# The compression of a sparse-attention layer: its operands written straight into SBUF, its chain run inside the projection phase

## The chip, the cores and the metric

The kernel runs on all 8 cores of one Trainium2 chip, each core on its own 256 of the 2048 tokens. Its time is the device time of the slowest core in microseconds (us). Every core recomputes the keys and values of all 2048 tokens, so no core talks to another.

## The reference, cut to what matters

One decoder layer: a combined projection, then three mixers (retention, a short convolution, native sparse attention), an output projection and an MLP. The change touches only how the sparse attention gets its *compressed* keys and values:

```
z = einsum('bsd,de->bse', rms_norm(x) , w_in)         # n_kc, n_vc: 128 columns each, 2 groups of 64
win_idx = arange(127)[:, None] * 16 + arange(32)      # windows of 32 tokens, one every 16
def compress(t, pe, w1, w2):
    blocks = kv_heads(t)[:, win_idx] + pe
    flat = blocks... reshape(b, n_cmp, G, 32 * 64)
    return silu(flat @ w1) @ w2                       # 2048 -> 64, silu, 64 -> 64
k_cmp = rms_norm(compress(k_c, pe_k, w1_k, w2_k), k_gain)
v_cmp = compress(v_c, pe_v, w1_v, w2_v)
p_cmp = masked_softmax(q @ k_cmp)                     # its sums choose the blocks of the selected branch
```

The window branch, the retention and the selected branch stand beside it and use other columns of z.

## The kernel before, in words

The program is three blocks, one after the other, each with its own stream per engine; all engines meet between two blocks: `projection_phase`, `mixers_phase`, output phase.

**Projection.** The tokens come in 8 chunks of 256. Products with fp32 accuracy are three products of halves that were split into a high and a low part: `x_hi`, `x_lo` and `hi`, `lo` of a weight block. Per chunk TensorE (PE) makes `kv(n)` (the columns that the compression needs, into `kv_ps`), `keys(n)`, `ret(t)` and the retention state. VectorE (DVE) takes `kv_ps` in `take_kv` (L636, two instructions a chunk) into `kv_out`, and SyncE stores that to the DRAM tensor `kv_scratch` (L314). After the 8 chunks come the 13 *fills* of the table `FILLS`: products for this core's own tokens over 8 more weight blocks, block `NKEY + b` for fill `(b, ...)`. A weight block goes through a short pipeline: DMA, `w_high` (ScalarE, ACT, L446, two halves), `w_low` (L571 on DVE for one half, L372 on GpSimd, POOL, for the other), then PE's `wait_w`. There are only two slots for a block, so `slot_free` lets `w_high(b)` start only when the last fill of block b-2 is done. ACT and DVE also take the fills out of PSUM (`take_own`, `take_window`, `take_conv`), and after fill 4 PE transposes the window keys (L867), which ACT copies out (L554, L555). Each engine runs its stream in the written order.

**The compression.** At the end of the projection SyncE loads `kv_scratch` back, transposed into windows `kvT_0`, `kvT_1`, and the weights `w1` (L907 to L918). In the mixers the pieces of `COMPRESSION` run: "first" (PE, L1649, 16 matmuls of 272 columns, 32 records in the trace), "later half" (ACT, L1340), "bias" (DVE, L1436, L1441), "exp" (ACT, L1335), "silu" (DVE, L1447 to L1449), "second" (PE, L1657), "squares" (DVE), a root (POOL, L1313, L1314), "normalise" (DVE), "pack" (PE, L1663), "keys" (DVE, L1470, L1471).

**The mixers.** `Plan` makes one list of steps, and every engine's stream follows it. It begins with the queries: squares (ACT, L1352), sums (DVE, L1504), root (POOL, L1283), normalise (DVE, L1511, L1512), high part (ACT, L1360), low part (DVE, L1518), 16 transposes (PE, L1676), eight copies out (ACT, L1373, L1374). PE's first other work is the retention's `fill qq` and `fill kz` (L1694) and the window's maxima (L1737, L1743), after which `row` (L1770) opens the window's scores.

Of the kernel before, what the change touches and what calls it, by code (L numbers as in the profile page):

```python
# [7 lines left out]
ALU = mybir.AluOpType  # L8
ACT = mybir.ActivationFunctionType
# [44 lines left out]
RAW_END = 30 * 1024  # L54
# [35 lines left out]
class Kept:  # L90


    def __init__(self, m, S, ident, conv_y):
# [17 lines left out]
        self.v_w = m.sb("v_w", [P, WIN_SLOTS, GROUPS, VROWS])  # L111
        self.ret_kv = m.sb("ret_kv", [P, OWN_TILES, 2 * RW])
# [12 lines left out]
def projection_phase(nc, a, kept, shared, windows, kv_scratch):  # L125
# [15 lines left out]
    with ExitStack() as stack:  # L141
        m = Space(nc, stack, "proj")
        ident = kept.ident
        x_raw, x_nat, kv_out, decayed, _, r1, r2, w_raw = shared

        w_late = m.sb("w_late", [P, 2, HK, WB])
        m.sb("tail_rest", [P, kept.tail_rest - KT * WB])
# [26 lines left out]
        kw_raw = flat[:, 0:WH * HEAD].rearrange("p (h d) -> p h d", d=HEAD)  # L174
        kw_sq = flat[:, WH * HEAD:2 * WH * HEAD].rearrange("p (h d) -> p h d", d=HEAD)
        kw_normed = flat[:, 2 * WH * HEAD:3 * WH * HEAD].rearrange("p (h d) -> p h d", d=HEAD)
# [7 lines left out]
        turn_ps = m.ps("turn", [P, BANK])  # L184

# [24 lines left out]
        kv_stored = m.sems("kv_stored", 2)  # L210
# [5 lines left out]
        state_used = m.sem("state_used")  # L216
        k_ssq_done = m.sem("k_ssq_done")
# [56 lines left out]
        def _(sp):  # L274
# [55 lines left out]
            for n in range(NC):  # L330
# [7 lines left out]
                if n >= 1:  # L338
                    store_kv(n - 1)
                if n == NC - 2:  # L340
                    load_w(NKEY)
            store_kv(NC - 1)
# [11 lines left out]
            windows.load_weights(sp, a)  # L354
            for b in range(2):
                sp.wait_ge(kv_stored[b], 16 * NC // 2)


            sp.wait_ge(k_turned, NC + 1)
            sp.wait_ge(state_used, PREFIX_TILES)  # L360
            for j in range(windows.KINDS):
                windows.load_kv(sp, a, kv_scratch, j)
            sp.wait_ge(tables_in, 16 * (2 * OWN_TILES + 2))

        @block.gpsimd
        def _(pool):
# [55 lines left out]
            link(nc.gpsimd.memset(kept.ka_w[64:, :, :].bitcast(F32), 0.0))  # L422
            link(nc.gpsimd.memset(kept.ka_s[MAX_ROW:MAX_ROW + 1, :, :].bitcast(F32), 1.0))
# [13 lines left out]
            for b in range(NKEY + 3, NKEY + NOWN):  # L437
                w_low(b)
# [126 lines left out]
        def _(dve):  # L565
# [60 lines left out]
            def take_kv(n):  # L626
# [6 lines left out]
                if n >= 2:  # L633
                    dve.wait_ge(kv_stored[n % 2], 16 * (n // 2))
# [1646 lines left out]
```

## Time and profile before

| | us |
|---|---|
| median of 3 runs | 700.26 (699.57 to 700.77) |
| span of the profiled execution, slowest core (7) | 704.1 |
| spans of the eight cores in it | 692.1 to 704.1 |
| PE busy | 651.8 (93%) |
| DVE, ACT, POOL busy | 325.0, 257.6, 209.9 |

The profile is of one execution and its own time is the span of its slowest core; the page has no larger number for it. It lies 3.8 above the median of the runs, so differences are worked out in it and then put on the median. "Busy" is a sum over the whole span, and the three phases have different limits. The projection ends at about 270 us, the mixers at about 488, the rest is the output phase. The granted clock of PE is given as a share of 2.4 GHz: 1.00 or 0.50 (1.2 GHz) in a stretch, or a mean of the two.

### The profile page before, as it was taken

What the parts mean: (1) busy time and instruction counts of PE and PEld (TensorE: products, weight loads), DVE (VectorE), ACT (ScalarE), POOL (GpSimd) and SP (SyncE); (2) the same over time, 40 slices, a digit from 0 to 9 for tenths busy, and PEclk for the clock granted to TensorE, in tenths of its full rate; (3) what the DMA queues carried; (4) which work ended last, traced back from release to release, by engine and by line L of the source; (5) the groups of instructions that cost most, each with busy time, mean ns of one, the idle gap of its engine ahead of it and who ended that gap; (6) DMA issues with size and microseconds to landing.
All of it is one profiled execution on the core that took longest, in us unless ns stands there. A gap on an engine that the chain in (4) does not pass through costs nothing. (4 is left out here: it accounts for less than half of the span.)

```text
span 704.1 us, 9331 instructions; the slowest of 8 cores (692.1 to 704.1 us)
## 1 busy us (share of the span) xinstructions
PE 651.8 (93%) x3752; PEld 534.0 (76%) x3752; DVE 325.0 (46%) x546; ACT 257.6 (37%) x400; POOL 209.9 (30%) x184
## 2 busy tenths in 40 slices
PE   1899999999999998698889999996989999999997
PEld 1788998899889997565545455443889999898996
DVE  3462544353326552533663736632657343424323
ACT  4642344133223632522123434335445433334330
POOL 1662255135422525621000000000225344342522
PEclk9899999999999998668579999999899999999999
DMA  8834341433134692700000000001546646555311
GB/s 207 252 128 143 113 125 48 143 113 108 51 88 155 178 213 60 240 0 0 1 0 1 0 1 0 1 0 61 189 170 239 215 168 215 179 180 183 116 60 61
DMA packets 27019, 77.59 MB, mean 110 GB/s; under 512 B 3520, under 2 KB 10560, under 8 KB 24896
## 3 DMA queue, kind: packets, MB, share of 16 engines
q1 hardware_dynamic: 26976, 77.00, 34.4%
q8 instruction: 30, 0.49, 0.3%
q14 instruction: 13, 0.11, 0.1%
HBM read 73.84 MB, written 3.15 MB: 109 GB/s over the span
## 5 line engine op out<-in xcount | busy, mean ns | idle before, releaser
L1945 POOL TENSOR_TENSOR out_down_lo<-lasting_down_raw,out_down_hi 128x2048 fp32r<-128x2048 f32 x17 | 79.1, 4650 | 286.1 <-ACT out_down_hi L1995 286.1
L2121 PE MATMUL out_up<-out_x2T_hi,out_up_hi 128*128 128x256 f32 x256 | 72.4, 283 | 1.9 <-DVE out_x2T_lo L2064 1.9
L2121 PE MATMUL out_up<-out_x2T_hi,out_up_lo 128*128 128x256 f32 x256 | 72.4, 283 | 0.0
L2121 PE MATMUL out_up<-out_x2T_lo,out_up_hi 128*128 128x256 f32 x256 | 72.4, 283 | 0.0
L1419 ACT ACTIVATE mix_probs<-mix_score 128x512 f32<-128x512 f32 x74 | 43.9, 598 | 75.8 <-PE mix_score L1795 56.1
L1828 PE MATMUL mix_selected<-mix_probs,kept_v_s 128*66 128x512 f32 x124 | 65.4, 610 | 0.0
L1567 DVE TENSOR_REDUCE mix_part_max<-mix_maxima 128x1 f32<-128x512 f32 (+1 forms) x64 | 42.7, 673 | 38.1 <-PE mix_maxima L1751 27.2
L1995 ACT CAST out_down_hi<-lasting_down_raw 128x2048 fp32r<-128x2048 f32 x20 | 38.1, 1907 | 46.2 <-PE out_acc L2103 43.6
L730 PE MATMUL proj_ret<-kept_w_tail_hi,proj_xT_hi 128*128 128x512 f32 x128 | 52.0, 406 | 2.0 <-POOL kept_w_tail_lo L372 2.0
L730 PE MATMUL proj_ks<-proj_w_head_hi,proj_xT_hi 128*128 128x256 f32 x192 | 53.7, 280 | 0.0
L730 PE MATMUL proj_ks<-proj_w_head_lo,proj_xT_hi 128*128 128x256 f32 x192 | 53.6, 279 | 0.0
L730 PE MATMUL proj_ks<-proj_w_head_hi,proj_xT_lo 128*128 128x256 f32 x192 | 53.6, 279 | 0.0
L730 PE MATMUL proj_ret<-kept_w_tail_lo,proj_xT_hi 128*128 128x512 f32 x128 | 51.4, 402 | 0.0
L730 PE MATMUL proj_ret<-kept_w_tail_hi,proj_xT_lo 128*128 128x512 f32 x128 | 51.2, 400 | 0.0
L2121 PEld LDWEIGHTS out_up<-out_x2T_hi,out_up_hi 128*128 128x128 f32 x256 | 49.1, 192 | 2.6 <-issue 2.1
L579 DVE SCALAR_TENSOR_TENSOR proj_xT_lo<-proj_x_raw,proj_gain,proj_xT_hi 128x256 fp32r<-128x256 f32 x64 | 39.5, 684 | 24.7 <-ACT proj_xT_hi L458 24.7
L730 PE MATMUL proj_kv<-proj_xT_hi,proj_w_head_hi 128*128 128x256 f32 x128 | 37.0, 289 | 14.6 <-DVE proj_w_head_lo L571 12.2
L2075 DVE TENSOR_SCALAR out_relu<-out_up 128x512 f32<-128x512 f32 x16 | 11.1, 692 | 85.2 <-PE out_up L2121 85.2
L2103 PE MATMUL out_acc<-out_down_hi,out_f_hi 128*128 128x512 f32 x128 | 50.0, 391 | 0.0
L2103 PE MATMUL out_acc<-out_down_lo,out_f_hi 128*128 128x512 f32 x128 | 50.0, 390 | 0.0
L2103 PE MATMUL out_acc<-out_down_hi,out_f_lo 128*128 128x512 f32 x128 | 49.8, 389 | 0.0
L2121 PEld LDWEIGHTS out_up<-out_x2T_lo,out_up_hi 128*128 128x128 f32 x256 | 49.1, 192 | 0.5
(348 smaller groups left out, 1599.1 us busy)
## 6 DMA issues: line engine op xcount, KB each, us to landing
lasting_up_raw<-in_w_up_blocks SPq DMA_DIRECT2D x16, 1024.0 KB, 5.8
lasting_down_raw<-in_w_down SPq DMA_DIRECT2D x16, 1024.0 KB, 4.9
proj_x_raw<-in_x_chunks SPq DMA_DIRECT2D x16, 512.0 KB, 7.1
proj_x_nat<-in_x_rows SPq DMA_DIRECT2D x16, 512.0 KB, 4.3
proj_w_raw<-in_w_blocks SPq DMA_DIRECT2D x14, 512.0 KB, 6.0
lasting_down_raw<-in_w_out SPq DMA_DIRECT2D x4, 1024.0 KB, 6.3
proj_w_late<-in_w_blocks SPq DMA_DIRECT2D x6, 512.0 KB, 4.4
kept_w_early<-in_w_blocks SPq DMA_DIRECT2D x4, 512.0 KB, 14.5
```

Of the source, the lines that this page charges most:

```text
L579: sub = nc.vector.scalar_tensor_tensor(out=x_lo[:, at, c:c + CHUNK], in0=x_raw[:, half, k, :], scalar=gain[:, at:at + 1], in1=x_hi[:, at, ...
L730: mm = nc.tensor.matmul(out, left(k), right(k), start=k == 0 and n == 0, stop=k == KT - 1 and n == len(pairs) - 1)
L1419: ins = nc.scalar.activation(probs[:, p % PR, :], score_ps[n % 2][:, :], ACT.Exp)
L1567: nc.vector.tensor_reduce(dst, bank[:, 0:keys], AX_X, ALU.max).then_inc(maxima_read, 1)
L1828: mm = nc.tensor.matmul(bank[0:VROWS, :], v, probs[:, p % PR, :], start=j == tiles[0], stop=j == tiles[-1])
L1945: return sub(dn_lo[:, d % 2, :, :], dn_raw[:, d % 2, :, :], dn_hi[:, d % 2, :, :].bitcast(F32), ALU.subtract)
L1995: nc.scalar.copy(dn_hi[:, d % 2, :, :], dn_raw[:, d % 2, :, :]).then_inc(dn_hi_done, 1)
L2075: nc.vector.tensor_scalar(relu[:, :, :], ps, 0.0, None, ALU.max).then_inc(relu_done, 1)
L2103: mm = nc.tensor.matmul(acc[t * CB + c][:, :], left[:, k, rows], w[:, d % 2, k, cols], start=first and k == 0 and n == 0, stop=last and k ...
L2121: mm = nc.tensor.matmul(up_ps[n % 2][:, j * T:(j + 1) * T], w[:, n % 2, k, cols], h[:, k, :], start=k == 0 and i == 0, stop=k == KT - 1 an ...
```

## The change

1. `take_kv` writes into a new SBUF tensor `kvT` in the windows' layout, by four instructions of 64 partitions (one for each group and half) in place of two of 128. `kv_scratch`, its 8 stores and its 8 loads are gone, and so are SyncE's waits for them.
2. `w1` is one load into `x_raw` (free after the last chunk), `w2` one into `tail_rest`, both early in the fills.
3. "first" runs on PE after fill 1, "second" after fill 4, "pack" after fill 7. The transposes of the window keys move from after fill 4 to after fill 5.
4. "later half" and "exp" stand in ACT's stream of the fills, bias, silu, squares, normalise and keys in DVE's, the root in POOL's (between the low parts of two blocks). The state's two copies move ahead of the fills.
5. The mixers have no compression left. "block rows" (ACT, L1345, the 32 rows of block numbers) now stands ahead of the merged list, and the memset of `cmp_a` (POOL, L1276) is in the projection. SyncE's loads of the output phase's first weights no longer wait for "first".

```diff
-    def store_kv(n):
-        sp.wait_ge(kv_read, n + 1)
-        sp.dma_start(kv_scratch[CHUNK_ORDER[n]], kv_out[:, n % 2, :, :]).then_inc(kv_stored[n % 2], 16)
...
+            sp.dma_start(kvT[:, :, NB, :], a["cmp_pe"]).then_inc(cmp_in, 16)
+            sp.wait_ge(x_lo_done, 2 * NC)
+            sp.dma_start(w1, a["cmp_w1"]).then_inc(cmp_in, 16)
... POOL
+            w_low(NKEY + 3)
+            w_low(NKEY + 4)
+            pool.wait_ge(kc_squared, 1)
+            link(nc.gpsimd.tensor_scalar(kc_mean, kc_ssq, 1.0 / HEAD, EPS, ALU.mult, ALU.add))
+            nc.gpsimd.tensor_tensor(kc_rstd, kc_mean, neg_half[:, 0:GROUPS], ALU.pow).then_inc(kc_powered, 1)
+            for b in range(NKEY + 5, NKEY + NOWN):
... ACT
             w_high(NKEY + 3)
+            for j in range(KINDS):
+                act.wait_ge(first_sum, j + 1)
+                nc.scalar.copy(later[j * HEAD:(j + 1) * HEAD, :],
+                               first_ps[j][(1 - j) * HEAD:(2 - j) * HEAD, :]).then_inc(later_copied, 1)
             take_own(taken[0])
             act.wait_ge(k_normed, NC + 1)
             nc.scalar.copy(kw_pack[:, :, HEAD:].bitcast(F32R), kw_normed).then_inc(k_high, 1)
+            act.wait_ge(bias_added, 1)
+            nc.scalar.activation(cmp_den, cmp_pre, ACT.Exp, scale=-1.0).then_inc(exp_done, 1)
             w_high(NKEY + 4)
... DVE, take_kv
-                if n >= 2:
-                    dve.wait_ge(kv_stored[n % 2], 16 * (n // 2))
-                for j in range(2):
-                    take = nc.vector.tensor_tensor(kv_out[:, n % 2, j, :]..., kv_ps[...], rstd_bc[...], ALU.mult)
+                for g in range(GROUPS):
+                    for half in range(2):
+                        take = nc.vector.tensor_tensor(
+                            kvT[half * HEAD:(half + 1) * HEAD, :, g * NC + CHUNK_ORDER[n], :]..., sums[...],
+                            scale[...], ALU.mult)
... DVE, the fills
             normalise(kw_raw, kw_normed, k_rstd[:, 0:WH], NC)
+            dve.wait_ge(exp_done, 1)
+            link(nc.vector.tensor_scalar(cmp_den, cmp_den, 1.0, None, ALU.add))
+            link(nc.vector.reciprocal(cmp_den, cmp_den))
+            nc.vector.tensor_tensor(cmp_act, cmp_pre, cmp_den, ALU.mult).then_inc(silu_done, 1)
             dve.wait_ge(k_high, NC + 1)
             nc.vector.tensor_tensor(kw_pack...).then_inc(k_packed, 1)
             w_low(NKEY + 4)
... PE
                 if f == 1:
                     turn(OWN_STEP)
+                    pe.wait_ge(cmp_in, 16 * 2)
+                    pe.wait_ge(kv_read, NC)
+                    for j in range(KINDS):
+                        if j == 1:
+                            pe.wait_ge(state_held, 1)
+                        for l in range(PAIRS):
+                            mm = nc.tensor.matmul(first_ps[j], w1[:, j, l, :], kvT[:, j, :, l * STRIDE:(l + 1) * STRIDE],
+                                                  start=l == 0, stop=l == PAIRS - 1)
+                        mm.then_inc(first_sum, 1)
                 if f == 4:
+                    pe.wait_ge(silu_done, 1)
+                    pe.wait_ge(w2_in, 16)
+                    for g in range(GROUPS):
+                        mm = nc.tensor.matmul(second_ps[:, g * P:(g + 1) * P], cmp_act[:, g, :], w2, ...)
+                if f == 7:
+                    pe.wait_ge(kc_packed, 1)
+                    ... (two transposes of kc_pack)
+                if f == 5:
                     pe.wait_ge(k_packed, NC + 1)
                     ... (the eight transposes of kw_pack)
```

DVE's stream in the fills before, from the low part of block `NKEY + 3` to that of `NKEY + 5` (`proj_w_head_lo` is a weight block's low half, `proj_x_raw` the window keys):

```order
L571 TENSOR_TENSOR proj_w_head_lo<-proj_w_raw,proj_w_head_hi 128x1024
L593 TENSOR_TENSOR proj_x_raw<-proj_x_raw,proj_k_rstd 128x512
L594 TENSOR_TENSOR proj_x_raw<-proj_x_raw,kept_k_gains 128x512
L695 TENSOR_TENSOR proj_x_nat<-proj_x_raw,proj_x_nat 128x8x64
L571 TENSOR_TENSOR proj_w_head_lo<-proj_w_late,proj_w_head_hi 128x1024
```

The same place now (`proj_tail_rest` is the window keys and the compression's small tiles, `proj_x_raw` its 256 columns before and after the silu):

```order
L613 TENSOR_TENSOR proj_w_head_lo<-proj_w_raw,proj_w_head_hi 128x1024
L747 TENSOR_TENSOR proj_tail_rest<-proj_kv,proj_tail_rest 64x1
L752 SCALAR_TENSOR_TENSOR proj_x_raw<-proj_kv,proj_tail_rest 64x2x127
L635 TENSOR_TENSOR proj_tail_rest<-proj_tail_rest,proj_k_rstd 128x512
L636 TENSOR_TENSOR proj_tail_rest<-proj_tail_rest,kept_k_gains 128x512
L758 TENSOR_SCALAR proj_x_raw<-proj_x_raw 128x256
L759 RECIPROCAL proj_x_raw<-proj_x_raw 128x256
L760 TENSOR_TENSOR proj_x_raw<-proj_x_raw 128x256
L762 TENSOR_TENSOR proj_x_nat<-proj_tail_rest,proj_x_nat 128x8x64
L613 TENSOR_TENSOR proj_w_head_lo<-proj_w_late,proj_w_head_hi 128x1024
```

The bias and the silu have come between the low parts of two weight blocks (the same additions for the second kind and for the last window alone are left out above).

ACT's stream at the start of the mixers before, from the last mask to the first window row (`mix_qb`, `consts_qa` are the queries, `mix_kzT` and `mix_qqT` the retention's transposes, `kept_ka_s<-mix_probs` the block rows):

```order
L1364 CAST consts_before<-mix_masks 128x128
L1340 COPY mix_later<-mix_selected 64x272 x2
L1335 ACTIVATE mix_cmp_den<-mix_cmp_pre 128x256
L1373 CAST mix_qb<-mix_prep 128x512
L1374 CAST consts_qa<-mix_prep 64x512
L1378 ACTIVATE mix_gates<-kept_z_own 128x24
L1384 COPY mix_qqT<-mix_prep 128x512
L1384 COPY mix_kzT<-mix_prep 128x512
L1345 CAST kept_ka_s<-mix_probs 32x2048 x2
```

The same place now:

```order
L1376 CAST consts_before<-mix_masks 128x128
L1385 CAST mix_qb<-mix_prep 128x512
L1386 CAST consts_qa<-mix_prep 64x512
L1390 ACTIVATE mix_gates<-kept_z_own 128x24
L1396 COPY mix_qqT<-mix_prep 128x512
L1357 CAST kept_ka_s<-mix_probs 32x2048 x2
L1396 COPY mix_kzT<-mix_prep 128x512
```

Two copies and the exponential ahead of the queries are gone, and the block rows stand ahead of the copy of `kz` (the six query copies out of the other banks, alike but for the bank, are left out in both).

## Rows read from the trace of the kernel before

**Rows 1.** The page: span, and busy time of each engine.
```profile
span 704.1 us, 9331 instructions; the slowest of 8 cores (692.1 to 704.1 us)
PE 651.8 (93%) x3752; PEld 534.0 (76%) x3752; DVE 325.0 (46%) x546; ACT 257.6 (37%) x400; POOL 209.9 (30%) x184
```
**Rows 2.** Busy time by stretch: us, each engine's busy us (count), PE clock, DMA share, GB/s.
```profile
212.00:264.00 52.00, 52.00 (x452) 51.91 (x451) 30.28 (x34) 21.94 (x32) 19.39 (x9) 1.00 0.74 183
270.40:282.00 11.60, 9.46 (x32) 7.27 (x32) 5.46 (x5) 3.92 (x10) 10.56 (x13) 0.82 0.30 82
```
**Rows 3.** Timeline of PE in the mixers: start us, us, instruction [idle before, releaser].
```profile
270.77 9.46 PE L1649 MATMUL mix_selected<-cmp_kvT,cmp_w 128*128 128x272 f32 x32 [0.95 <-PEq L141]
282.50 0.66 PE L1676 MATMUL mix_prep<-lasting_ident,mix_q_pack 128*128 128x128 f32 x4 [2.27 <-DVE mix_q_pack L1518]
...
289.68 0.67 PE L1737 MATMUL mix_maxima<-kept_ka_w,consts_qa 96*128 96x384 f32 x1
...
292.21 1.22 PE L1657 MATMUL mix_selected<-mix_w,mix_cmp_act 128*128 128x128 f32 x4 [0.74 <-DVE mix_cmp_act L1449]
...
305.03 1.09 PE L1770 MATMUL mix_score<-consts_ident_r,mix_neg_max_window 128*128 128x128 f32 x4
```
**Rows 4.** Busy time by stretch, PE and PEld with the compression's operand alone.
```profile
275.00:279.00 4.00, 4.00 (x19) 3.31 (x18) 1.00 0.04 4
```
**Rows 5.** Timeline of PE in the projection's fills.
```profile
223.19 0.60 PE L815 MATMUL proj_turn<-lasting_ident,proj_k_pack 128*128 128x128 f32 x4
...
234.53 0.28 PE L730 MATMUL proj_ks<-proj_w_head_hi,proj_xT_hi 128*128 128x256 f32 x1
...
239.98 0.60 PE L867 MATMUL proj_turn<-lasting_ident,proj_x_nat 128*128 128x128 f32 x4
...
240.77 0.37 PE L730 MATMUL proj_ks<-proj_w_head_hi,proj_xT_hi 128*128 128x256 f32 x1
```
**Rows 6.** Timeline of ACT, in the fills and at the mixers' start.
```profile
229.29 2.00 ACT L446 CAST proj_w_head_hi<-proj_w_raw 128x1024 fp32r<-128x1024 f32 x2 [2.82 <-PE proj_ret L730]
...
235.17 0.62 ACT L544 CAST proj_x_nat<-proj_x_raw 128x512 fp32r<-128x512 f32 x1 [3.00 <-DVE proj_x_raw L594]
235.70 1.99 ACT L446 CAST proj_w_head_hi<-proj_w_late 128x1024 fp32r<-128x1024 f32 x2
...
284.02 0.42 ACT L1335 ACTIVATE mix_cmp_den<-mix_cmp_pre 128x256 f32<-128x256 f32 x1 [1.63 <-DVE mix_cmp_pre L1441]
...
290.68 3.69 ACT L1345 CAST kept_ka_s<-mix_probs 32x2048 fp32r<-32x2048 f32 x2
```
**Rows 7.** Timeline of POOL: a low part in the fills, the memset in the mixers.
```profile
231.38 2.49 POOL L372 TENSOR_TENSOR proj_w_head_lo<-proj_w_raw,proj_w_head_hi 128x1024 fp32r<-128x1024 f32 x1
...
272.61 0.31 POOL L1276 MEMSET consts_cmp_a<- 64x256 f32 x1
```
**Rows 8.** Timeline of DVE, in the fills and in the mixers.
```profile
231.52 2.89 DVE L593 TENSOR_TENSOR proj_x_raw<-proj_x_raw,proj_k_rstd 128x512 f32<-128x512 f32 x1
234.44 0.69 DVE L594 TENSOR_TENSOR proj_x_raw<-proj_x_raw,kept_k_gains 128x512 f32<-128x512 f32 x1
...
236.77 1.22 DVE L571 TENSOR_TENSOR proj_w_head_lo<-proj_w_late,proj_w_head_hi 128x1024 fp32r<-128x1024 f32 x1 [0.26 <-ACT proj_w_head_hi L446]
...
289.85 1.75 DVE L1448 RECIPROCAL mix_cmp_den<-mix_cmp_den 128x256 f32<-128x256 f32 x1
291.64 0.52 DVE L1449 TENSOR_TENSOR mix_cmp_act<-mix_cmp_pre,mix_cmp_den 128x256 f32<-128x256 f32 x1
```
**Rows 9.** DVE's waits in the chunks (20 to 203 us), and the line that takes `kv_ps`.
```profile
DVE proj_k_normed L593 <- POOL proj_k_rstd L385: 50.1, 7, 7.7
L636 DVE TENSOR_TENSOR proj_kv_out<-proj_kv,proj_rstd_bc x16: 578/589/606, 37.2 to 200.9; 128x256 f32<-128x256 f32 x16
```
**Rows 10.** Busy time of PE by stretch in the mixers, and its clock.
```profile
288.00:312.00 24.00, 21.62 (x91) 0.51 0.29 109
336.00:360.00 24.00, 21.07 (x61) 0.50 0.00 1
```

More of the change, by code:

```diff
@@ L184, in projection_phase @@
         turn_ps = m.ps("turn", [P, BANK])
+        first_ps = [bank[:, 0:FIRST] for bank in (kv_ps, state_ps)]
+        second_ps = kv_ps[:, BANK - KINDS * P:]
+        packed_ps = state_ps[:, BANK - GROUPS * P:]
         consts_in = m.sem("consts_in")
@@ L353, in _ @@
                 load_w(b)
[L354 to L363, printed above, removed]
+                if b == LATE[0]:
+                    sp.dma_start(w2, a["cmp_w2"]).then_inc(w2_in, 16)
+            sp.wait_ge(tables_in, 16 * (2 * OWN_TILES + 2 + GROUPS))
         @block.gpsimd
@@ L682, in _ @@
                 take_keys(n)
+            dve.wait_ge(state_used, PREFIX_TILES)
+            pair = state_ps[:, 0:RET_HEADS // 2 * P].rearrange("p (q v d) -> p q v d", v=2, d=HEAD)
+            held = kept.state[HEAD:, :, :].rearrange("p (q v) d -> p q v d", v=2)
+            nc.vector.tensor_copy(held[:, :, 0, :], pair[0:HEAD, :, 0, :])
+            nc.vector.tensor_copy(held[:, :, 1, :], pair[HEAD:, :, 1, :]).then_inc(state_held, 1)
             w_low(NKEY + 1)
@@ L930 @@
           "read output", "output sums")
-COMPRESSION = ("first 0", "first 1", "later half", "bias", "exp", "silu", "second", "block rows", "squares", "normalise", "pack", "keys")
 FILLS = [piece[5:] for piece in PIECES if piece.startswith("fill")]
@@ L963, in __init__ @@
         prep = self.prep(0)
-        self.steps = queries[:5] + self.compression(0, 2) + queries[5:6] + self.compression(2, 5) + queries[6:]
+        self.steps = queries[:5] + queries[5:6] + queries[6:]
         self.steps += prep[:5]
@@ L967, in __init__ @@
         window = window[:HPG] + following[:HPG] + window[HPG:]
-        self.steps += merge(merge(prep[5:], self.compression(5, len(COMPRESSION))) + self.prep(1), window)
+        self.steps += [("compress", 0, "block rows")]
+        self.steps += merge(prep[5:] + self.prep(1), window)
         self.steps += merge(self.compressed(0) + self.select(0), following[HPG:])
@@ L1053, in compressed, with mixers_phase @@
         return [("compressed", u), ("weights", u), ("scores", u, CMP, 0), ("values", u, CMP, 0), ("post", u, CMP)]
-    @staticmethod
-    def compression(first, last):
-        return [("compress", 0, piece) for piece in COMPRESSION[first:last]]
-def mixers_phase(nc, a, kept, windows, kv_scratch, mixed, ahead):
+def mixers_phase(nc, a, kept, S, mixed, ahead):
     plan = Plan(OWN_TILES)
-    S = kv_scratch.shape[0] * CHUNK
-    KINDS = 2
-    NW = S // STRIDE
-    PAIRS = CMP_LEN // 4
-    assert NW == P
     PR = 5
@@ L1332, in _ @@
                     piece = step[2]
-                    if piece == "exp":
-                        act.wait_ge(bias_added, 1)
-                        nc.scalar.activation(cmp_den[:, :, :], cmp_pre[:, :, :], ACT.Exp, scale=-1.0)\
-                            .then_inc(exp_done, 1)
-                    elif piece == "later half":
-                        for j in range(KINDS):
-                            act.wait_ge(first_sum, j + 1)
-                            nc.scalar.copy(later[j * HEAD:(j + 1) * HEAD, :],
-                                           first_ps[j][(1 - j) * HEAD:(2 - j) * HEAD, :]).then_inc(later_copied, 1)
-                    elif piece == "block rows":
-                        act.wait_ge(rows_in, 16 * (1 + GROUPS))
+                    if piece == "block rows":
+                        act.wait_ge(rows_in, 16)
                         for g in range(GROUPS):
@@ L1474, in compress @@
+                if piece == "convolution":
                     link(nc.vector.tensor_tensor(conv_u[:, :, :], kept.conv_in[:, 0, :, :], kept.conv_in[:, 1, :, :],
```

270 lines of the change are left out of this document (101 added, 169 removed).

## The prediction

> **What bounds the kernel now.** I first read the page's head for the busy shares [rows 1]: PE is busy 93% of a span of 704.1 us, so a PE instruction added in a full stretch costs its whole length. The chain of waits comes next; it is followed back only through the output phase, so it says nothing of the place of this change. So I cut the span into stretches [rows 2]. In the fills (212 to 264 us) PE is busy 52.00 of 52.00 us at a granted clock of 1.00: nothing fits in there for free. At the start of the mixers (270.4 to 282) PE is busy 9.46 of 11.6 us, all of it the compression's 32 first records. The timeline of PE [rows 3] says what that work costs today: it ends at 270.77 + 9.46 = 280.23, and the next PE instruction, the queries' transposes at 282.50, waits 2.27 us for DVE's `q_pack` low part. The chain of the queries (ACT, DVE, POOL, DVE, ACT, DVE) sets that moment, not PE. **So the compression's first products are hidden today, in a hole that the queries leave, and the change moves them to where PE has no hole.**
>
> **The change part by part.** Times are those of the profiled execution, core 7.
>
> *Products moved into the fills.* At clock 1.00, 19 records start within 4.00 + 0.39 us (each lasts some 0.39, so those that reach into the stretch count): 0.231 us apart [rows 4]. 32 of them are 7.4 us. "Second" took 1.22 us in the mixers at half clock [rows 3]; the next start follows after 0.87, so 0.45 at full clock. "Pack" is two of the transposes of which eight take 240.77 - 239.98 = 0.79 [rows 5]: 0.2. The eight themselves move within the fills and cost the same. Sum 8.05 us, all on PE's path.
>
> *The stall at the silu.* PE's fill b needs the low parts of its block, and these follow the fill two before it. A fill lasts 239.98 - 234.53 = 5.45 us [rows 5]; ACT's `w_high` begins 0.2 after the earlier fill's end (229.29), POOL's low part 2.09 after that and lasts 2.49 [rows 6, 7]: 4.8 of the 5.45. Only 0.65 us of slack is in the ring, and DVE and ACT get new links in it. I set the end of fill 2 to 0 and follow `NKEY+3` and `NKEY+4`:
> - ACT: high part 0.2 to 2.2, the two copies to 3.0. DVE: bias (1.6 us in the same timeline of the mixers, 282.36 to 283.98; from the first copy's end at 2.65) to 4.3, beside POOL's low part, 2.3 to 4.8.
> - DVE: the normalisation's first product. Before it took 2.89 us, though its second, of the same size, took 0.69 [rows 8]: it was held until POOL's low part ended (231.38 + 2.49 = 233.87, DVE done at 234.41) [rows 7, 8]. So it ends now at 4.8 + 0.55 = 5.35, the second at 6.05.
> - ACT: copy of the high part 0.62 and exponential 0.42 to 7.1 [rows 6]; only then `w_high(NKEY+4)`, which fill 3's end (5.45) had freed: 7.1 to 9.1. POOL's low part follows at 9.15 and ends at 11.65.
> - DVE: sum 0.33, reciprocal 1.75 to 9.3, product 0.52 [rows 8]. Its two inputs lie in SBUF and POOL has begun at 9.15, so it is held as the row above was: done at 12.05. Then the window keys' low part 0.69 and `w_low(NKEY+4)` 1.22: 14.0.
> - PE: fill 4 ends at 10.9, "second" could end at 11.35, and fill 5 needs `w_low(NKEY+4)`: it starts at 14.0. **Stall 2.65 us.**
> The bounds of this term: below 0.4 (nothing is held: DVE done at 11.75), above 4 (POOL is held in turn once more, by the same 1.2 to 1.4 us of DVE).
> The Trainium skill, page "SBUF — State Buffer", section "Who interferes with whom", says that VectorE and GpSimd share one pair of SBUF ports as an exclusive lock, that a VectorE instruction with two SBUF inputs meets a GpSimd one that reads SBUF there, and that the later one waits for the whole of the earlier. By that rule the trace agrees (2.89 against 0.69), and without it the stall would be the 0.4 of the lower bound.
>
> *The stall at the window keys.* Their transposes (PE, after fill 4 before) now come after fill 5. ACT's four copies of them (2.4 us in ACT's timeline, 242.80 to 245.18) stand ahead of `w_high(NKEY+6)` in its stream; before they ran beside fill 5, now they start 0.95 after its end. 0.95 + 2.4 + 2.0 + 2.55 (POOL) = 7.9 us, and PE has until then two transposes' groups and fills 6 and 7, 0.8 + 5.75 + 0.2 = 6.7. **Stall 1.2 us** (bounds 0 and 2).
>
> *DVE in the chunks.* Four instructions in place of two. The row has 0.59 us for 128x256 [rows 9]; half the partitions do not show what they cost, so between 2 x 0.59 less and 2 x 0.59 more per chunk. I take no less than the same each, +1.2 us a chunk. It is hidden: DVE waits up to 7.7 us a chunk for POOL's root, 50.1 us in all [rows 9], and PE comes back to `kv_ps` only after the chunk's other products. 0, bounds 0 and +2. Queued behind these are `take_keys` and the low parts of x.
>
> *DRAM scratch.* Stores and loads fall away, but no PE instruction waits for them: the last loads land before the mixers begin. SyncE is free earlier, and nothing waits for its weights in the fills. 0.
>
> *The mixers.* Their start is paced by the queries' chain: the memset of 0.31 us ahead of POOL's root goes [rows 7], -0.3. ACT's copies of the queries waited for the exponential (284.02, done 284.4) though the first bank was there at 283.2: -1.1; but PE comes out of 12 idle us and its first four transposes may run at half clock (the mean was 0.82 in this stretch, after the projection's narrow last products [rows 2]), +0.45. The sum to the first window maximum (289.68 before) is -0.95. From there to `row` (305.03) PE did 0.74 of waiting, 0.87 "second" and 0.28 "pack" [rows 3]. Now ACT's block rows (3.69 us [rows 6]) stand ahead of the copy of `kz`, so PE waits for that about 1.85 us in place of them; a `fill qq` of 0.85 comes ahead of `row` and is missing after it. Together to `row` and past it -1.45. Bounds: 0, and -5 where DVE's pieces (silu 2.6, the rest about 3.5) were on the path too.
>
> Sum: 8.05 + 2.65 + 1.2 + 0 - 1.45 = **+10.45 us**. On the profiled execution 704.1 becomes 714.5, on the median **700.26 becomes 710.7**.
>
> **Rivals.**
> - *The stalls are absorbed* (nothing is held, or the order falls luckily by the 0.15 us between 9.15 and 9.3): 8.05 + 0.4 + 0 - 1.45 = +7.0, 707.3. For it: that margin is small. Against: the held row [rows 8].
> - *The mixers give back more*: every DVE and ACT piece was on the path, -5 in place of -1.45: 707.1. Against: PE, not DVE, is the busy one there, 21.62 of 24 us [rows 10].
> - *A longer cold stretch.* PE is busy 21.62 us from 288 to 312 at clock 0.51 [rows 10]. Coming out of 12 idle us, with less work in the hole, it may stay at 1.2 GHz some 8 us of busy time longer: +4, 714.7. The Trainium skill, page "TensorE: Matmul & The Clock Gate", section "HAM oscillation — how this bites in real kernels", says that waits between bursts of matmuls throttle the clock again and that the next burst starts cold. By that rule the hole of 12 us costs this half speed at its end, which I have in the sum only for four transposes.
> - *Faster* (the other side): without the compression's waits the mixers' PE work packs so densely that the clock is 1.00 where it was 0.5. Each us of busy time so turned saves half: 21.62 and 21.07 us [rows 10] would save 21. It decides from 20.9 us turned on: the first stretch alone gives 10.8 (699.9, no change), with a third of the second 14.3: 696.4. Against: the work taken out makes the stretch emptier, and from 336 on nothing is changed.
>
> **How the numbers follow.** Forecast 0.50 (710.7; its own range 708 to 714); absorbed stalls 0.19; more given back 0.12; longer cold 0.11; the clock rival 0.05, of which 0.03 faster; another 0.03 for no change or a gain that I do not see. A change below 0.2% (1.4 us) can't be told from none in this kernel. Slower 0.93, same 0.03, faster 0.04. The range 705 to 715 takes in the two milder cases and the cold one, and leaves out under 2 in 10.
>
> **What would show it.** In the profile after: 32 records of 272 columns on PE in the fills, about 0.23 us apart at clock 1.00; a wait of PE for DVE's silu product or low part ahead of fill 5, 2 to 3 us; one for POOL's low part ahead of fill 8, about 1; the projection's end some 12 us later; PE idle 11 to 12 us at the mixers' start; the first window maximum about 1 us earlier after that start. The forecast is wrong if the fills end less than 8 us later, if PE finds other work in the hole, or if the stretch to `row` shrinks by over 4.

## The result: 2.4% slower, more than predicted

The changed kernel takes 717.08 us (median of four runs, 716.15 to 718.62) against 700.51 for the kernel before, timed beside it (699.57, 700.26, 700.77, and 710.75, which the ratio leaves out). The ratio is 1.0244, with a 95% interval of 1.0225 to 1.0263. That is 16.6 us more; forecast were 10.45 us, and 717.1 lies above the range of 705 to 715. The direction was right, the size was not.

The page of the changed kernel (span, busy times, granted clock in 40 slices):

```profile
span 716.8 us, 9325 instructions; the slowest of 8 cores (704.2 to 716.8 us)
PE 653.5 (91%) x3752; PEld 535.8 (75%) x3752; DVE 335.1 (47%) x562; ACT 257.8 (36%) x400; POOL 211.0 (29%) x184
PEclk9899999999999998557669999999899999999999
```

Against [rows 1] PE is busy 1.7 us longer while the span grows by 12.7, so most of the growth is PE waiting. But these are two different cores: core 7 was the slowest before, core 3 is now. That difference turned out to be the point, so both are cut here at the same five instructions: the start of the last product of the chunks, the first gates product (the last fill), the first transpose of the queries, the first maximum of the selected branch, the end.

| stretch | core 7 before | core 7 after | core 3 before | core 3 after |
|---|---|---|---|---|
| to the last product of the chunks | 212.1 | 210.3 | 211.4 | 213.5 |
| fills | 51.4 | 63.1 | 51.4 | 62.9 |
| gates to queries' transposes | 19.0 | 19.5 | 19.2 | 19.0 |
| queries to first selected maximum | 54.3 | 53.2 | 45.9 | 53.5 |
| to the end of the span | 367.3 | 368.2 | 368.9 | 367.9 |
| span | 704.1 | 714.3 | 696.9 | 716.8 |

The "queries to first selected maximum" row is called the *front* below. The rows behind core 3's column, PE's timeline of the kernel before (start us, us, instruction, idle before it and who ended it):

```profile
211.44 0.40 PE L730 MATMUL proj_ret<-kept_w_tail_hi,proj_xT_lo 128*128 128x512 f32 x1
262.87 0.17 PE L730 MATMUL proj_ks<-proj_gate_hi,proj_xT_hi 128*128 128x24 f32 x1
282.09 0.66 PE L1676 MATMUL mix_prep<-lasting_ident,mix_q_pack 128*128 128x128 f32 x4 [2.48 <-DVE mix_q_pack L1518]
288.51 1.11 PE L1694 MATMUL mix_prep<-lasting_ident,consts_kz 128*128 128x128 f32 x4 [1.73 <-ACT mix_qqT L1384]
293.50 2.02 PE L1699 MATMUL mix_prep<-mix_qqT,mix_kzT 128*128 128x128 f32 x8
297.67 0.41 PE L1705 MATMUL mix_prep<-kept_ret_kv,mix_ret_scores 128*128 128x64 f32 x2
301.67 0.64 PE L1770 MATMUL mix_score<-consts_ident_r,mix_neg_max_window 128*128 128x128 f32 x4
328.03 0.41 PE L1751 MATMUL mix_maxima<-kept_ka_s,consts_qa 96*128 96x384 f32 x1 [0.69 <-DVE consts_qa L1577]
```

and of the changed kernel, the same core (with the POOL instruction that ends just ahead of fill 8):

```profile
213.48 0.40 PE L809 MATMUL proj_ret<-kept_w_tail_hi,proj_xT_lo 128*128 128x512 f32 x1
249.56 0.71 PE L954 MATMUL proj_kv<-proj_tail_rest,proj_x_raw 128*128 128x128 f32 x4 [0.67 <-DVE proj_x_raw L760]
251.30 0.39 PE L809 MATMUL proj_ks<-proj_w_head_hi,proj_xT_hi 128*128 128x256 f32 x1 [1.03 <-DVE proj_w_head_lo L613]
262.29 2.46 POOL L402 TENSOR_TENSOR proj_w_head_lo<-proj_w_late,proj_w_head_hi 128x1024 fp32r<-128x1024 f32 x1 [5.55 <-ACT proj_w_head_hi L482]
264.85 0.36 PE L809 MATMUL proj_ks<-proj_xT_hi,proj_w_head_hi 128*128 128x258 f32 x1 [1.00 <-issue]
276.38 0.18 PE L809 MATMUL proj_ks<-proj_gate_hi,proj_xT_hi 128*128 128x24 f32 x1
295.36 1.11 PE L1622 MATMUL mix_prep<-lasting_ident,mix_q_pack 128*128 128x128 f32 x4 [12.47 <-DVE mix_q_pack L1489]
305.52 2.08 PE L1645 MATMUL mix_prep<-mix_qqT,mix_kzT 128*128 128x128 f32 x8 [1.78 <-ACT mix_kzT L1396]
309.51 0.69 PE L1651 MATMUL mix_prep<-kept_ret_kv,mix_ret_scores 128*128 128x64 f32 x2 [0.47 <-DVE mix_ret_scores L1500]
319.44 1.09 PE L1717 MATMUL mix_score<-consts_ident_r,mix_neg_max_window 128*128 128x128 f32 x4
348.90 0.66 PE L1698 MATMUL mix_maxima<-kept_ka_s,consts_qa 96*128 96x384 f32 x1 [0.69 <-DVE consts_qa L1548]
```

The reader is to see two things. The waits are where the forecast put them: 0.67 and 1.03 ahead of fill 5, 1.00 ahead of fill 8 (the profile names no engine there, but POOL's low part ends at 264.75), 12.47 in the emptied hole, 1.78 for ACT's copy of `kz`. And the retention's pair of 64-column products takes 0.69 where it took 0.41: it runs at half clock, 1.2 GHz, now. Mean clocks, first of core 3 before (each engine's busy us and count, then PE clock, DMA share, GB/s):

```profile
288.00:298.00 10.00, 8.73 (x43) 7.08 (x44) 6.93 (x13) 4.74 (x4) 4.46 (x7) 0.52 0.51 148
298.00:302.00 4.00, 3.89 (x36) 3.53 (x36) 3.18 (x12) 0.00 (x0) 0.90 (x2) 1.00 0.02 4
```

then of core 3 after:

```profile
281.00:302.00 21.00, 7.47 (x34) 6.59 (x34) 6.38 (x7) 9.47 (x22) 16.72 (x21) 0.50 0.75 241
305.50:324.00 18.50, 16.78 (x71) 13.39 (x72) 6.06 (x15) 1.98 (x4) 3.89 (x6) 0.50 0.00 1
```

and of core 5 after, where the same place lies 3.8 us earlier than on core 3 (`kz` at 297.4, its wait from 299.4 to 301.7):

```profile
301.69 1.65 PE L1645 MATMUL mix_prep<-mix_qqT,mix_kzT 128*128 128x128 f32 x6 [2.30 <-ACT mix_kzT L1396]
298.00:301.70 3.70, 1.40 (x10) 0.86 (x8) 1.11 (x2) 3.64 (x4) 3.27 (x6) 0.50 0.04 18
301.70:315.60 13.90, 12.87 (x60) 11.00 (x61) 5.15 (x12) 0.19 (x1) 2.42 (x4) 0.50 0.00 1
```

Before, the clock is back at 2.4 GHz at 298, after a stretch in which PE was busy 8.73 of 10 us. After, behind the wait PE is busy 16.78 of 18.5 us on core 3 and 12.87 of 13.9 on core 5, and still at 1.2 GHz. On these two cores it does not fall at the wait: core 3 was at 1.2 GHz from 281 on, core 5 was at 2.4 GHz from 294.5 to 298 and down again before its wait began. What is new is that it does not come back as it did before. So it is on five of eight cores (the first retention output to `row`: 9.9 us on cores 1, 2, 3, 5, 7, but 6.4 to 6.7 on 0, 4, 6; before it was 4.0 on seven cores, with fewer products in it). In the profiled execution of before only core 7 was at half clock at the outputs [rows 10], and core 7 is the core on which the prediction was worked out.

In many executions on the chips used for the experiments one die, or both, had a lower mean clock and ran some per cent longer, whatever the kernel; so the kernels are compared below by a *core measure*, the median span of the cores on dies whose mean clock is within 0.012 of that kernel's best die (with 0.009 or 0.015 in place of 0.012 no value moves by more than 0.3 us).

### The profile page after: what moved, and what is told of

Its sections match the earlier page's. It is cut to its first block and busy times, and to the rows that moved or that the text cites. A ratio compares the mean times of both kernels' runs of the same rounds, so it can differ in the third digit from the quotient of the medians.

```text
span 716.8 us, 9325 instructions; the slowest of 8 cores (704.2 to 716.8 us)
## 1 busy us (share of the span) xinstructions
PE 653.5 (91%) x3752; PEld 535.8 (75%) x3752; DVE 335.1 (47%) x562; ACT 257.8 (36%) x400; POOL 211.0 (29%) x184
## 5 line engine op out<-in xcount | busy, mean ns | idle before, releaser
L1431 ACT ACTIVATE mix_probs<-mix_score 128x512 f32<-128x512 f32 x74 | 44.0, 599 | 75.6 <-PE mix_score L1742 56.5
L1773 PE MATMUL mix_selected<-mix_probs,kept_v_s 128*66 128x512 f32 x124 | 65.3, 610 | 0.0
L809 PE MATMUL proj_ks<-proj_w_head_hi,proj_xT_hi 128*128 128x256 f32 x192 | 53.8, 280 | 1.0 <-DVE proj_w_head_lo L613 1.0
```

What stands on the lines that cost most here:

```text
L809: mm = nc.tensor.matmul(out, left(k), right(k), start=k == 0 and n == 0, stop=k == KT - 1 and n == len(pairs) - 1)
L1431: ins = nc.scalar.activation(probs[:, p % PR, :], score_ps[n % 2][:, :], ACT.Exp)
L1773: mm = nc.tensor.matmul(bank[0:VROWS, :], v, probs[:, p % PR, :], start=j == tiles[0], stop=j == tiles[-1])
```

## The experiments

Two theories were set against each other. **A**: the 12 us hole that the change leaves on PE at the start of the mixers keeps the clock down (the rival "a longer cold stretch" of the prediction). **C**, formed when A fell: the hole does no harm; what does is the wait for ACT's copy of `kz`, which comes from ACT's copies of the block rows (3.7 us) now standing ahead of it. A theory B stands in the first two expectations: the hole does nothing, and at most the new order of steps costs. C is B made definite.

Beside the times stands the core measure. "Fills" is read from the profiled executions, and "front" is the median over their cores (those of dies that count for the core measure) of the stretch from the queries' first transpose to the first selected maximum.

| kernel | core measure (cores) | fills | front |
|---|---|---|---|
| before | 696.1 (132) | 51.4 | 46.9 |
| sbuf_only | 696.8 (16) | 51.4 | 48.3 |
| before_hole_emptied | 696.5 (32) | 51.4 | 48.6 |
| before_warm | 696.3 (24) | 51.4 | 47.3 |
| before_gaps_filled | 696.0 (24) | 51.4 | 47.0 (die 1) |
| before_rows_early | 703.0 (28) | 51.4 | 53.8 |
| after | 712.0 (32) | 62.9 or 64.6 | 52.4 |
| hole_filled, both runs | 711.3 (28) | 62.9 to 65.3 | 52.2 |
| after_no_first | 706.1 (80) | 56.5 or 58.1 | 52.6 |
| gap_filled | 707.8 (32) | 64.6, on one core 62.9 | 46.8 |
| rows_later | 705.7 (32) | 62.9 or 64.5 | 45.7 |
| rows_keys_back, both runs | 704.0 (56) | 60.9 | 45.5 |

The first four runs:

**hole_filled.**

```diff
         def _(pe):
+            for n in range(16):
+                nc.tensor.matmul(selected_ps[n // 8][:, 0:272], ret_kv[:, 0, 0:P], ret_kv[:, 1, 0:272], ...)
             for step in plan.steps:
```

> The changed kernel with 16 products of 272 columns put back at the start of the mixers on PE, where nothing uses their result (they multiply two slices of ret_kv into the two selected banks). Theory A (an empty hole of 12 us on PE leaves the granted clock at 0.50 through the retention's outputs, which then take 9.9 us instead of 4.0 from the first output to `row`): the products end before the queries' transposes and delay nothing, the outputs are back at 4 us on most cores, and the time falls by about 6 us, 717.1 to 711. Theory B (the mixers are slower by their new order of steps, block rows ahead of the copy of kz and one retention fill more ahead of `row`): 717, unchanged.

The median was 729.9 us (727.8 to 757.2), with 713.4 for the kernel before on that chip. No gain is to be seen, but its clock stood at 0.81 in many stretches, a level between the two, so the run was repeated as hole_filled_2 (below).

**before_hole_emptied.** In the kernel before, `for l in range(PAIRS)` of "first" became `range(1)`: two of the 16 products are left.

> The kernel before with 14 of the 16 products of `first` left out (one of each kind stays), so that PE's hole at the start of the mixers is nearly empty and nothing else differs. Theory A: the work was hidden but it kept the clock up, so that the kernel gets slower by about 6 us with less work: 706.5. Theory B: no change, 700.3, since the work was hidden; the compression's chain may also be ready earlier, worth at most 1 us.

703.5 us (699.7 to 706.9), core measure 696.5 against 696.1: emptying the hole costs nothing on the typical core. PE idles 9.56 us ahead of the queries. Their transposes behind it run at half clock (1.12 us for the first four, 0.66 in the kernel before), but the retention's outputs run at full clock on seven of eight cores (PE's timeline, core 3):

```profile
280.35 1.12 PE L1676 MATMUL mix_prep<-lasting_ident,mix_q_pack 128*128 128x128 f32 x4 [9.56 <-DVE mix_q_pack L1518]
286.77 1.12 PE L1694 MATMUL mix_prep<-lasting_ident,consts_kz 128*128 128x128 f32 x4 [1.73 <-ACT mix_qqT L1384]
291.76 1.94 PE L1699 MATMUL mix_prep<-mix_qqT,mix_kzT 128*128 128x128 f32 x8
295.78 0.39 PE L1706 MATMUL mix_prep<-kept_state,mix_qqT 128*128 128x64 f32 x2
```

No wait stands ahead of L1699 here. Theory A is badly hurt: with a hole nearly as long the front takes 48.6, and 48.3 in sbuf_only, which ran beside it and has the hole full. The hidden work did keep the clock up for the queries, but that was worth no time.

**after_no_first.** The same edit in the changed kernel's fills (two of 16 products left).

> The changed kernel with 14 of the 16 products of `first` left out of the fills. Both theories: 28 records of 0.231 us = 6.5 us less on PE in the fills, 717.1 to 710.6, if the products' price is what the records say and the weight ring hides none of it. If the ring paced the fills (its stalls grow as the products go), the gain is only 3 to 5 us.

712.2 us (709.8 to 712.9), 4.9 less, and the core measure falls by 5.9. In the fills, 62.9 becomes 56.5: 6.4 us for 28 records, 0.229 each. The price of a record was right, and the ring of weight blocks hid none of it.

**sbuf_only.** The kernel before with the operands written into SBUF by four DVE instructions, no DRAM scratch, and the whole chain in the mixers:

```diff
-                    for j in range(2):
-                        take = nc.vector.tensor_tensor(kv_out[:, n % 2, j, :]...)
+                for g in range(GROUPS):
+                    for half in range(2):
+                        take = nc.vector.tensor_tensor(kvT[half * HEAD:(half + 1) * HEAD, :, g * NC + ..., :]...)
... SyncE, after the window keys' transposes
+            sp.dma_start(w1, a["cmp_w1"]).then_inc(cmp_in, 16)
```

> The kernel before with the first part of the change alone: the operands are written into SBUF by four DVE instructions a chunk, no DRAM scratch, one load of the weights w1 after the window keys' transposes; the whole chain stays in the mixers. Theory A: 700.3, no change within 0.7 us, since DVE has room in the chunks and PE waited for no load. The rival, that four DVE instructions a chunk are part of the 16.6 us: up to +2, 702.3.

Its four runs took 701.5 to 718.2 us, those of the kernel before on that chip 700.1 to 736.8; core measure 696.8 against 696.1, fills 51.4. The first half of the change is free within what these runs tell. The four instructions cost twice what the two did: one on 64 partitions takes 590 ns, one on 128 took 589 [rows 9] (instruction and count: shortest/median/longest ns):

```profile
L681 DVE TENSOR_TENSOR proj_kvT<-proj_kv,proj_rstd_bc x32: 583/590/604, 39.2 to 203.6; 64x256 f32<-64x256 f32 x32
```

Then the runs on theory C.

**rows_later.** The changed kernel, ACT's stream with the first copy of `kz` ahead of the block rows again:

```diff
-        self.steps += [("compress", 0, "block rows")]
-        self.steps += merge(prep[5:] + self.prep(1), window)
+        self.steps += merge(merge(prep[5:], [("compress", 0, "block rows")]) + self.prep(1), window)
```

> The changed kernel with one swap in ACT's stream: the copies of the block rows (3.7 us) stand behind the first copy of kz again, as in the kernel before, instead of ahead of it. Theory C (PE's wait of 2.3 us for that copy, at 299.4 us of core 5, breaks the dense stretch in which the clock came back, so that the retention's outputs and what follows run at 0.50 until about 322 on five of eight cores): the wait goes (about 1.9) and the clock comes back some 15 us earlier on most cores (about 6): 717.1 to 709. Theory A (the empty hole before it decides): only the wait goes, 715.

712.4 us (710.5 to 714.4): 4.7 less by the runs, 6.3 by the core measure; C said 8, A said 2. The front falls from 52.4 to 45.7. PE's timeline of core 0: the wait is 0.31, the outputs are at full clock, as they start on seven of eight cores.

```profile
296.63 0.66 PE L1639 MATMUL mix_prep<-lasting_ident,consts_kz 128*128 128x128 f32 x4 [1.07 <-ACT mix_qqT L1395]
297.96 1.16 PE L1644 MATMUL mix_prep<-mix_qqT,mix_kzT 128*128 128x128 f32 x8 [0.31 <-ACT mix_kzT L1395]
300.72 0.43 PE L1650 MATMUL mix_prep<-kept_ret_kv,mix_ret_scores 128*128 128x64 f32 x2
307.07 0.64 PE L1716 MATMUL mix_score<-consts_ident_r,mix_neg_max_window 128*128 128x128 f32 x4
```

On core 5 the wait is gone as well, and still the outputs run at half clock (0.63), and the front takes 49.6:

```profile
296.32 2.07 PE L1644 MATMUL mix_prep<-mix_qqT,mix_kzT 128*128 128x128 f32 x8 [0.31 <-ACT mix_kzT L1395]
300.54 0.63 PE L1650 MATMUL mix_prep<-kept_ret_kv,mix_ret_scores 128*128 128x64 f32 x2
```

**gap_filled.** The changed kernel with products that nothing uses in that wait, which stays:

```diff
+                    if name == "scores" and i == 0:
+                        for n in range(3):
+                            nc.tensor.matmul(selected_ps[0][:, 0:272], ret_kv[:, 0, 0:P], ret_kv[:, 1, 0:272], ...)
```

> The changed kernel with three products of 272 columns, whose result nothing uses, on PE ahead of its wait for ACT's copy of kz; the wait itself stays. Theory C, if it is the idle time that holds the clock down: the clock comes back early and the time falls by 4 to 6 us, 717.1 to 712. Theory A, or if the wait matters only by its length: 717.

713.8 us (711.4 to 715.2), 3.3 less; core measure 4.2 less, front 46.8, 5.6 less. This separates the wait from the clock. The wait itself is as long as before: the scores start 4.34 us after `kz`'s transposes, as they do at 301.18 and 305.52 in the changed kernel. Yet the outputs behind it are at full clock on all eight cores (core 0):

```profile
298.14 0.65 PE L1644 MATMUL mix_prep<-lasting_ident,consts_kz 128*128 128x128 f32 x4 [1.07 <-ACT mix_qqT L1396]
299.41 1.59 PE L1633 MATMUL mix_selected<-kept_ret_kv 128*128 128x272 f32 x6
302.48 1.16 PE L1649 MATMUL mix_prep<-mix_qqT,mix_kzT 128*128 128x128 f32 x8 [1.48 <-ACT mix_kzT L1396]
305.24 0.43 PE L1655 MATMUL mix_prep<-kept_ret_kv,mix_ret_scores 128*128 128x64 f32 x2 [0.83 <-DVE mix_ret_scores L1500]
```

So idle PE time there holds the clock down. Of rows_later's 6.3 us about 4 are the clock and 2 the wait by the core measure; by the fronts (52.4, 46.8, 45.7) it is 5.6 and 1.1. The core measure may show too little, since the longer fills (64.6) came on seven cores of gap_filled's profiled execution and on three of the changed kernel's.

**before_rows_early.** The mirror: in the kernel before, `chain[2:3]` (the block rows) is moved ahead of the merged list, which swaps the same two copies.

> The kernel before with the same swap the other way: ACT copies the block rows ahead of the first copy of kz. Theory C: a wait of about 1.9 us appears there on PE, and the outputs' stretch falls to 0.50 on most cores: 700.3 to 708. Theory A: the wait alone, 702.

716.0 us (709.6 to 718.7), longer than both theories had it. The core measure rises by 6.9, to 703.0, and the front goes from 46.9 to 53.8: near C's 7.7 more, far from A's 1.7. The wait appears where it should (core 3):

```profile
291.65 2.08 PE L1701 MATMUL mix_prep<-mix_qqT,mix_kzT 128*128 128x128 f32 x8 [1.78 <-ACT mix_kzT L1386]
```

**before_warm.** The kernel before with five such products in the 2.6 us of idle PE ahead of the first selection's transpose, just before the clock falls to 0.50 for some 24 us [rows 10].

> The kernel before with five products of 272 columns (2.3 us at full clock), whose result nothing uses, in PE's idle 2.6 us ahead of the first selection's transpose, which waits for DVE at 326.75 us of core 3. If idle time there is what drops the clock to 0.50 from about 327 to 351 (PE busy 21 of 24 us), the stretch stays at 1.00 and the time falls by 5 to 9 us, 700.3 to 694. If the clock falls for another reason, no change.

703.1 to 712.1 us, with 700.1 to 719.8 for the kernel before on that chip; core measure 696.3 against 696.1: nothing. The fall came a few us later, and the rest of the stretch (331 to 352) was at 0.51 as before:

```profile
321.00:331.00 10.00, 8.98 (x46) 5.77 (x45) 5.70 (x22) 2.41 (x6) 0.00 (x0) 0.99 0.01 2
331.00:352.00 21.00, 18.76 (x52) 11.21 (x52) 15.30 (x38) 3.86 (x12) 0.00 (x0) 0.51 0.00 0
```

**before_gaps_filled.** Ten such products in three gaps at the mixers' start (3, 4 and 3).

> The kernel before with ten products of 272 columns, whose result nothing uses, in three idle gaps of PE at the start of the mixers: three ahead of the queries' transposes (2.5 us idle), four ahead of the first fill qq (2.1), three ahead of the first fill kz (1.7). If idle time there drops the clock at 285 to 288 us, it stays at 1.00 until 297 and the 8 us of busy time there take half: 4 us less on most cores, 700.3 to 696.5. If the clock falls all the same, as it did in before_warm: 700.3, or 1 us more where a product runs into the work behind it.

730.2 us (727.2 to 734.6), with 729.1 for the kernel before on that chip. The core measure, here from die 1 alone, is 696.0 against 696.1. The clock did stay up: on core 6, 1.00 over all of 284 to 301, where core 5 of before has a mean of 0.63 from 282 to 296. It brought no time. With PE faster the next wait grew: on core 5 "second" waits 1.90 us for the silu where it waited 0.77. So the higher clock was worth nothing here, where PE is not what is waited for: in the kernel before, this place is paced by DVE's and ACT's chains.

```profile
284.00:301.00 17.00, 13.27 (x96) 10.27 (x95) 12.07 (x29) 8.14 (x13) 8.58 (x15) 1.00 0.54 188
292.47 0.71 PE L1662 MATMUL mix_selected<-mix_w,mix_cmp_act 128*128 128x128 f32 x4 [1.90 <-DVE mix_cmp_act L1449]
```

**rows_keys_back.** rows_later, with `if f == 5:` of the window keys' transposes set back to `if f == 4:`, behind "second".

> The kernel of rows_later with the window keys' transposes on PE behind fill 4 again (right after `second`) instead of behind fill 5. Their inputs are ready 0.7 us after the silu's product, while PE waits anyway for the low part of the next block, so they cost nothing there; ACT's copies of them run beside fill 5 again, and the wait of 1.0 us ahead of fill 8 goes: 712.4 to 710.6 if the stalls in the fills are what the ring's arithmetic says. If ACT's copies collide with w_high instead, or the fills are paced otherwise: 712.4.

> The kernel of rows_keys_back once more, whose first runs were all disturbed on one die. On the other die its fills took 60.9 us from the last product of the chunks to the gates, against 62.9 in the changed kernel and 51.4 before. If that is worth what it says on PE's path: 710.6; if it is given back in the mixers: 712.4, as rows_later.

The first run gave 733.8 us (732.2 to 774.1), with 729.1 for the kernel before on that chip; the second 718.2 (714.8 to 726.6), with 717.7 (712.0 to 720.8). Neither is the 710.6 or the 712.4 of the expectations. By the core measure it is 704.0, 1.7 below rows_later, and its fills take 60.9 where they took 62.9. Of the three waits in the fills one is left, 0.67 us for the silu; the one ahead of fill 5 and the one ahead of fill 8 are both gone.

**hole_filled_2.**

> The kernel of hole_filled once more, since the chip held the clock at 0.81 in many stretches of its first run. Theory A: 711, and the stretch from the first retention output to `row` 4 to 6.4 us on most cores. Theory C (the wait for ACT's copy of kz decides, and the hole does not): 717 within 1.5 us, and that stretch 8 to 10 us on half of the cores or more, as in the changed kernel.

728.6 us (722.2 to 745.6), with 717.7 for the kernel before on that chip; core measure 711.3 against 712.0, of both runs together. On core 4 the products end ahead of the queries and PE's clock is 1.00 from 284 to 297. It is at 0.50 from 298 to 315 all the same; the wait for `kz`, from 299.0 to 301.3, lies in that stretch:

```profile
279.89 9.58 PE L1615 MATMUL mix_selected<-kept_ret_kv 128*128 128x272 f32 x32 [0.80 <-PEq L143]
291.57 0.66 PE L1625 MATMUL mix_prep<-lasting_ident,mix_q_pack 128*128 128x128 f32 x4 [2.11 <-DVE mix_q_pack L1489]
301.30 2.08 PE L1648 MATMUL mix_prep<-mix_qqT,mix_kzT 128*128 128x128 f32 x8 [2.33 <-ACT mix_kzT L1396]
284.00:297.00 13.00, 8.10 (x45) 6.37 (x43) 5.29 (x6) 6.66 (x16) 11.94 (x16) 1.00 1.01 347
298.00:315.00 17.00, 13.64 (x65) 11.30 (x64) 6.06 (x14) 3.43 (x4) 5.50 (x10) 0.50 0.01 4
```

The first output to `row` takes 9.9 us on five of eight cores here, as C had it. With before_hole_emptied this settles A: the hole can be filled or emptied at no cost or gain beyond 0.7 us, while filling, removing or adding the wait moves the core measure by 4.2, 6.3 and 6.9.

## Why the prediction was wrong

**The step that failed is the mixers' term, -1.45, and in it the price of the wait for `kz`: a new wait on PE was put at its length alone, set off against waits and products that left.** Its length was near (1.85 forecast, 1.78 measured on core 3, 2.30 on core 5). What the runs showed in its place is about 4 us more, since the products behind it run at 1.2 GHz where they ran at 2.4 GHz (gap_filled, core measure 4.2, front 5.6); by the core measure all that lies behind the fills costs some +4.3, not -1.45.

A second step hid this: "on the median 700.26 becomes 710.7" puts the difference of core 7 on a median that is set by other cores. The forecast knew that the execution lay 3.8 above the median, but not why. Core 7 alone stayed at half clock until 312 [rows 10], the others until 293 to 299, and so it had already paid what the change makes the others pay. Its front was 54.3 before and 53.2 after, while the median core went from 46.9 to 52.4. A sum on core 3 would have had the fills' +11.5 and had then to ask what a new wait of 1.8 us does where PE paces the work behind it.

That core 7 went from 704.1 to 714.3, +10.2 where the sum said +10.45, is in part luck. The +10.2 is -1.7 ahead of the fills, +11.7 in them and +0.2 behind them. The -1.7 has nothing to do with the change: among the cores of the execution of before, the last product of the chunks begins anywhere from 207.3 to 214.4. Without it core 7 would be at +11.9.

The terms one by one:

| term | forecast | measured |
|---|---|---|
| products in the fills, 32 records | +7.4 | 6.4 for 28 of them (after_no_first), so 7.3 |
| stall at the silu, ahead of fill 5 | +2.65 | 0.67 + 1.03 = 1.7 |
| stall at the window keys, ahead of fill 8 | +1.2 | 1.00 |
| fills in all (with "second", "pack") | +11.9 | +11.5 on four cores, +11.7 on core 7, +13.1 to 13.3 on three |
| DVE in the chunks, DRAM scratch | 0 | 0 (sbuf_only: +0.7 in the core measure) |
| wait for the copy of `kz` | 1.85 | 1.78 (core 3), 2.30 (core 5) |
| mixers, the front alone | | -1.1 on core 7, +5.5 at the median core |
| mixers, all behind the fills | -1.45 | +0.2 on core 7, +2.7 at the median core of this execution, +4.3 by the core measure (15.9 less 11.6) |

*The fills* were right in the mean. The chain to the silu went as the forecast had it, only a little faster. Count again from the end of fill 2, 0.2 us ahead of ACT's high part, so at 237.84 on core 3:

```profile
238.04 2.00 ACT L482 CAST proj_w_head_hi<-proj_w_raw 128x1024 fp32r<-128x1024 f32 x2 [10.16 <-PE proj_ret L809]
242.09 1.07 DVE L635 TENSOR_TENSOR proj_tail_rest<-proj_tail_rest,proj_k_rstd 128x512 f32<-128x512 f32 x1
246.83 2.40 POOL L402 TENSOR_TENSOR proj_w_head_lo<-proj_w_late,proj_w_head_hi 128x1024 fp32r<-128x1024 f32 x1 [4.22 <-ACT proj_w_head_hi L482]
247.01 2.49 DVE L760 TENSOR_TENSOR proj_x_raw<-proj_x_raw 128x256 f32<-128x256 f32 x1
```

The normalisation's first product was held until POOL's low part was done and ended at 5.3 (5.35 forecast). The silu's last product, 0.52 before [rows 8], took 2.49; it ended 0.27 us after POOL's low part, at 11.66 (12.05 forecast). This agrees with the Trainium skill, page "SBUF — State Buffer", section "Who interferes with whom". Fill 5 began at 13.46 (14.0 forecast), fill 4 ended at 11.05 (10.9), and "second" took 0.71 of the time between (0.45): so 1.7 of waiting in place of 2.65.

On cores 0, 2 and 4 the fills cost 1.6 to 1.8 more than on the others: after the two waits ahead of fill 5 their clock fell for a few us (a mean of 0.79 from 246 to 254 on core 0). The forecast had no term for that.

*The mixers.* The term's own pieces do not add up to -1.45: -0.95 to the first window maximum, then -1.89 for what left and +1.85 for the wait, make -1.0. No run shows the other 0.45. The first piece held: the first window maximum came 0.6 us earlier after the gates' product on core 7 and 1.5 at the median core. The loss is behind it; from there to `row` core 3 went from 12.4 to 17.5 us. *The rival "a longer cold stretch"* had this effect, at +4 and a chance of 0.11, but put it on the hole; before_hole_emptied and hole_filled_2 rule that out. The Trainium skill, page "TensorE: Matmul & The Clock Gate", section "HAM oscillation — how this bites in real kernels", lets waits between bursts slow the next burst. In this case the trace agrees behind the hole: the queries' first four transposes take 1.11 us behind 12.47 idle us and 1.12 behind 9.56, and 0.66 in the kernel before, which has no such hole; the forecast's +0.45 for that was right. At the wait for `kz` the products behind it run at half clock too, and at full clock when the wait is filled (gap_filled), though on cores 3 and 5 the clock was down before the wait began.

*The clock rival* ("faster") did not come: no core of the changed kernel had the mixers' start at 1.00. Neither did *the stalls are absorbed* (1.7 and 1.0 us of them were there) or *the mixers give back more*.

*The slowest core* adds its own. Between the core measure and the time lie 4.4 us before (696.1, 700.5) and 5.1 after (712.0, 717.1), some 1.8 of it outside any core's span, so the time moved by 0.7 more than the typical core.

The runs split the 15.9 us of the core measure between before and after: 6.3 for the swap of the block rows, 1.7 for the place of the window keys' transposes, and the 7.9 that are left in rows_keys_back, whose fills cost 9.4 and whose front gives 1.4 back. No version of the changed kernel that was run beat the kernel before: the 8 us of products in the fills were hidden there.

## What to carry to other kernels

Work a change out on a core that stands for the runs, not on the slowest core of one execution, and first ask why that one is the slowest; where cores differ by their clock, do the sum for both kinds. Price a new wait on TensorE not by its length alone but also by the clock of the stretch behind it, above all where TensorE paces that stretch, and remember that the clock was worth nothing where another engine paced the place. And a small filler step (here 3.7 us of copies that nobody needs for some 40 us) must not stand ahead of a copy that TensorE waits for.

## What the hardware showed that was not expected

- A wait of about 2 us at one place cost some 4 us more than itself through the clock, while an idle hole of 9.6 to 12.5 us shortly before cost nothing measurable, though the transposes behind it ran at half clock. Behind the hole PE still waited for POOL and ACT (on core 5 for POOL's part 0.68 us where it was 2.11 before, so the slower transposes used up a wait); behind the `kz` wait it set the pace. How the clock is decided stays open: with the wait filled it was up on all eight cores, but core 5 of rows_later and core 7 of the kernel before kept half clock there without any such wait.
- Filling an idle gap with products that nothing uses gave 4.2 us in one place (gap_filled), nothing in two others (before_warm, before_gaps_filled), and in one of these the clock did rise as wanted.
- A granted clock of 0.81, between the two levels, appeared in six of the fourteen profiled executions, on one die or both (in before_rows_early on two cores of a die only), over stretches of up to 85 us in which PE was as busy as elsewhere. In hole_filled, core 3:

```profile
372.50:450.00 77.50, 75.02 (x259) 39.90 (x258) 34.77 (x77) 27.25 (x58) 0.00 (x0) 0.81 0.00 1
```

- Which core is the slowest changes from run to run. The spans of one execution lay 12.6 us apart in the changed kernel, and 15.4 in one of after_no_first.
